# Interleaving the tail of one pass with the convolution and pooling loop of the next

## What was changed

The tail no longer stands between the passes. Tile i of pass p-1's tail is multiplied behind iteration i of pass p's first loop, with tail_fa of tile i-1 and tail_fb of tile i-2; the last two steps (tail_fa 7, tail_fb 6 and 7) come ahead of the merge loop. The reload of wo at a new sequence moves from the first loop into the merge loop, two steps to a chunk. The last pass's tail stays at the end.

```diff
--- before.py
+++ after.py
@@ -709,12 +709,16 @@
             prep_norm(0, t)
             prep_back_raw(t)
         setup_b()
-        pend = []
-
-        def run_pend(n):
-            for _ in range(n):
-                if pend:
-                    pend.pop(0)()
+        def tail_step(pp, i):
+            if 0 <= i < 8:
+                tail_mm(pp, i)
+            if 0 <= i - 1 < 8:
+                tail_fa(pp, i - 1)
+            if 0 <= i - 2 < 8:
+                tail_fb(pp, i - 2)
+
+        def seq_of(pp):
+            return (pp * TP) // SEQ
 
         for p in range(NPASS):
             nxt = p + 1 < NPASS
@@ -722,11 +726,7 @@
                 g = i // 2
                 if i % 2 == 0:
                     pool_A(p, g)
-                    if i == 0:
-                        conv_chunk(p, i, hook1=lambda: (run_pend(2), pool_chain(p, g, 0)),
-                                   hook2=lambda: (run_pend(1), pool_chain(p, g, 1)))
-                    else:
-                        conv_chunk(p, i, hook1=lambda: pool_chain(p, g, 0), hook2=lambda: pool_chain(p, g, 1))
+                    conv_chunk(p, i, hook1=lambda: pool_chain(p, g, 0), hook2=lambda: pool_chain(p, g, 1))
                 else:
                     pool_B(p, g)
                     if i == 7 and nxt:
@@ -734,7 +734,14 @@
                     conv_chunk(p, i)
                 if p == 0 and i == 1:
                     setup_gate()
+                if p > 0:
+                    tail_step(p - 1, i)
                 drain_pool_work(2)
+            if p > 0:
+                tail_step(p - 1, 8)
+                tail_step(p - 1, 9)
+                if seq_of(p) != seq_of(p - 1):
+                    load_wo(seq_of(p))
             if nxt:
                 prep_norm(p + 1, 0)
             for j in range(8):
@@ -745,19 +752,10 @@
                     if j + 1 < 8:
                         prep_norm(p + 1, j + 1)
                     prep_back(p + 1, j)
-                drain_pool_work()
+                drain_pool_work(2)
             drain_pool_work(16)
-            tail_mm(p, 0)
-            tail_mm(p, 1)
-            tail_fa(p, 0)
-            for t in range(6):
-                tail_mm(p, t + 2)
-                tail_fa(p, t + 1)
-                tail_fb(p, t)
-            pend.extend([lambda p=p: tail_fa(p, 7), lambda p=p: tail_fb(p, 6), lambda p=p: tail_fb(p, 7)])
-            if nxt and ((p + 1) * TP) % SEQ == 0:
-                load_wo(((p + 1) * TP) // SEQ)
-        run_pend(len(pend))
+        for i in range(10):
+            tail_step(NPASS - 1, i)
         P.final_wait("sp")
         P.emit()
     assert len(order) == NCH
```

## The program it belongs to

```python
h = rmsnorm(x, norm_g[l]) * (1.0 + scale[:, None, :]) + shift[:, None, :]
z = h @ w_in[l] + b_in[l]
a_v, a_g, b_B, b_C, b_v, b_g, m_a, m_b = split_cols(z)
y_a = multiscale_pool_residual(a_v, pool_w[l]) * pool_scale[l] * jax.nn.silu(a_g)
o_a = y_a @ w_out_a[l]
y_b = b_B * causal_depthwise_conv(b_C * b_v, conv_w[l], conv_b[l]) * jax.nn.silu(b_g)
o_b = y_b @ w_out_b[l]
merged = jax.nn.sigmoid(m_a) * o_a + jax.nn.sigmoid(m_b) * o_b
x = x + gate[:, None, :] * (merged @ w_o[l])
return rmsnorm(x, final_g)
```

## Where the time went without the edit

| | before |
|---|---|
| time, median of two | 2802.12 us (2800.96 to 2803.29) |
| profiled execution, its time | 2824.79 us |
| profiled execution, span of the slowest core | 2823.2 us |
| spans of the 8 cores | 2791.4 to 2823.2 us |
| granted TensorE clock of the cores | 0.967 to 0.980 |
| busy, TensorE matmul | 2600.8 us (92%) |
| busy, VectorE | 1333.4 us (47%) |
| busy, ScalarE | 953.2 us (34%) |
| busy, GpSimd | 494.7 us (18%) |
| chain that ended last | TensorE 75%, VectorE 9%, DMA 8%, issue 4%, ScalarE 3% |
| accumulating transfer of x into a tail tile | 64 of 512 KB, median 5.9 us from issue to landing |

### Profiler output for the unedited kernel

The page is one execution under the profiler, slowest core; times in us unless marked ns, Lnnn a source line. Parts: engine busy times, 40 slices in busy tenths (PEclk is TensorE's granted clock), DMA queues, the critical chain, the costliest instruction groups (busy, mean ns, idle before and its releaser), DMA issues.

```text
span 2823.2 us, 36075 instructions; the slowest of 8 cores (2791.4 to 2823.2 us)
## 1 busy us (share of the span) xinstructions
PE 2600.8 (92%) x12256; PEld 1178.0 (42%) x12256; DVE 1333.4 (47%) x2324; ACT 953.2 (34%) x1305; POOL 494.7 (18%) x779
## 2 busy tenths in 40 slices
PE   0689998999979999999989999899998999989995
PEld 0334443444434444444434444344443444434442
DVE  1356435563356633654355733545325663355523
ACT  2312443224422353323442244322443225432212
POOL 0013211111112311111112221111111331111110
PEclk9989999999999999999999999888998999999998
DMA  8345657456665566545675556644557556564544
GB/s 161 68 62 85 109 104 151 75 80 107 116 134 83 94 112 123 106 74 97 112 155 81 83 110 107 138 61 64 105 106 149 86 86 114 103 120 72 75 75 120
DMA packets 125604, 286.61 MB, mean 102 GB/s; under 512 B 14064, under 2 KB 14192, under 8 KB 125040
## 3 DMA queue, kind: packets, MB, share of 16 engines
q0 software_dynamic: 106560, 216.58, 50.5%
q1 hardware_dynamic: 18864, 67.73, 6.9%
HBM read 433.67 MB, written 33.55 MB: 165 GB/s over the span
## 4 chain that ended last, share of the span: by engine, by line
PE 75%; DVE 9%; DMA 8%; issue 4%; ACT 3%; DVEq 0%; ACTq 0%; POOLq 0%; SPq 0%
PE ps_z L467 55%; PE ps_z L484 16%; DMA sb_xn<-x 4%; DMA sb_xt<-x 2%; DMA y<-sb_xn 2%; PE ps_z L597 2%; DVE sb_xn L695 2%; DVE sb_sa L565 1%; DVE sb_r L570 1%; DVE sb_nwt L360 1%; PE ps_z L409 1%; PE ps_z L651 1%; DVE sb_sb L565 1%; ACT sb_xn L673 1%; ACT sb_xnb L685 1%
## 5 line engine op out<-in xcount | busy, mean ns | idle before, releaser
L467 PE MATMUL ps_z<-sb_hT,sb_wsl 128*128 128x512 bf16 x8192 | 1863.0, 388 | 62.9 <-ACT sb_u L546 29.6
L467 PEld LDWEIGHTS ps_z<-sb_hT,sb_wsl 128*128 128x128 bf16 x8192 | 813.9, 100 | 1080.1 <-issue 202.3
L255 POOL DMA_DIRECT2D sb_wsl<-ws x640 | 340.5, 536 | 2000.8 <-PE ps_z L467 1435.3
L620 DVE TENSOR_TENSOR sb_t<-ps_z,sb_t 128x1024 f32<-128x1024 f32 x64 | 78.4, 1225 | 352.7 <-ACT sb_t L618 352.7
L484 PE MATMUL ps_z<-sb_yb,sb_wsl 128*128 128x512 bf16 x1024 | 231.5, 379 | 0.0
L484 PE MATMUL ps_z<-sb_ya,sb_wsl 128*128 128x512 bf16 x1024 | 231.4, 379 | 0.0
L651 PE MATMUL ps_z<-sb_wo,sb_mg 128*128 128x512 bf16 x896 | 194.7, 379 | 0.0
L618 ACT ACTIVATE sb_t<-ps_z,sb_cvec 128x1024 f32<-128x1024 f32 x64 | 71.2, 1113 | 360.5 <-PE ps_z L467 360.5
L350 DVE TENSOR_SCALAR sb_nwt<-sb_nwt 128x1 f32<-128x1 f32 x128 | 19.6, 153 | 352.5 <-ACT sb_xnb L685 187.6
L515 ACT ACTIVATE sb_t<-ps_z,sb_cvec 128x1024 f32<-128x1024 f32 x64 | 71.3, 1113 | 333.0 <-PE ps_z L467 332.9
L508 DVE SCALAR_TENSOR_TENSOR sb_v<-ps_z,sb_cvec,sb_t 128x1024 f32<-128x1024 f32 x64 | 82.2, 1284 | 210.4 <-PE ps_z L467 210.3
(11 more groups left out here) (76 smaller groups left out, 1737.3 us busy)
## 6 DMA issues: line engine op xcount, KB each, us to landing
sb_wsl<-ws POOLq DMA_DIRECT2D x640, 256.0 KB, 4.0
sb_xt<-x SPq DMA_DIRECT2D x64, 512.0 KB, 4.7
sb_xn<-x POOLq DMA_DIRECT2D x64, 512.0 KB, 5.9
y<-sb_xn SPq DMA_DIRECT2D x64, 512.0 KB, 4.6
sb_wo<-wo POOLq DMA_DIRECT2D x32, 256.0 KB, 4.1
sb_ya<-adaw POOLq DMA_DIRECT2D x1, 2048.0 KB, 19.9
sb_yb<-adaw POOLq DMA_DIRECT2D x1, 2048.0 KB, 34.7
sb_mg<-adaw POOLq DMA_DIRECT2D x1, 2048.0 KB, 55.0
```

The source lines that it names most:

```text
L255: lambda e, dst=dst, src=src: e.dma_start(out=dst[:].rearrange("p k n -> p (k n)"), in_=src),
L467: ins = e.matmul(Z[zb][:, sblk * 512:(sblk + 1) * 512], w[:, k, :], hT[hb][:, k, sblk * 512:(sblk + 1) * 512], start=(k == 0), stop=(k == 7))
L620: P.op("dve", lambda e: e.tensor_tensor(out=t2[:], in0=Z[zob][:], in1=t2[:], op=ALU.mult), reads=[bZ[zob], bT2[ti]], writes=[bT2[ti]])
```

## Timing with the edit

Change in run time: -1.6%.

| | before | after |
|---|---|---|
| time, median | 2802.12 us | 2757.84 us |
| ratio to before, 95% interval | | 0.9836 [0.98, 0.9871] |
| profiled execution, its time | 2824.79 us | 2758.16 us |
| span of the slowest core | 2823.2 us | 2756.6 us |
| spans of the other seven cores | 2791.4 to 2820.0 us | 2742.8 to 2754.8 us |

The kernel is 44.3 us (1.6%) faster. The profiled core of before ended some 30 us behind the cores of the other die, so the two pages' busy times overstate the gain. The ratio and its interval come from more executions than the two behind 2802.12 us; the two medians alone give 0.984.

The account below looks back on a forecast made before the run. The prediction took TensorE to bound the kernel (2600.8 of 2823.2 us busy). Its terms gave 2802 - 125 + 73 = 2750 us, stated as 2755 us, between 2718 and 2792 us.

Parts of the forecast that it names:

- 125 us taken away: All savings at pass boundaries: 63 us, 24 us at line 597, about 4 us for the merged tile, 34 us of slow matmuls.
- 73 brought back: New losses: 28 us for hT's eviction, 27 us for a late bank, 18 us of slow matmuls.
- the bank that comes late: Head of the merge: tile 7's square waits some 7 us for its transfer, freeing a bank about 4 us late; 27 us.
- 18 us of slow matmuls: After both kinds of new gap, hT's eviction and the late bank, slow matmuls may cost 18 us.
- the eviction of hT: End of a pass: the next matmul needs all of hT and waits about 4 us, seven times, 28 us.
- the merged tile: About 4 us of TensorE's wait for the merged tile was to be saved.
- all 62.9 us of idle at the projections: TensorE idle at line 467, read as pass-boundary waits from PSUM freed late; 63 us to be saved.
- doubt about the clock: The sum 2750 was stated as 2755 us because the clock term rests on one boundary.
- 34 us were put down for slow matmuls: Matmuls after the old boundary gaps: 8.75 us for 32 where 7.07 is usual, about 4.8 us in all, seven times.
- 24 of the 25 us at the pooling matmuls: Line 597: 24 us of wait go, since a tail tile now stands between the pooling chain and its use.
- the squares wait for the accumulating transfer: Old tail at seven boundaries: ScalarE's squares wait, VectorE queues, PSUM is freed late; 62.9 and 25.3 us of TensorE idle.
- The rival: VectorE frees a bank 3.5 us late in each of 56 inserted tiles, 196 us: 2946 us; chance of slower 0.06.

## Looking back

### Why the time fell by 1.6%, and where the prediction was right

**The cause.** Before, the tail of a pass (its output stage, eight tiles of 128 tokens) ran eight tiles back to back at 3.45 us each on TensorE, but a tile's way through ScalarE, the accumulating transfer, VectorE and the store took 5.3 us a tile and more, so ScalarE copied the last tile out 15 us after TensorE had finished it. Banks, and then the pooling chain of the next pass, came late, and TensorE stood idle some 12 us and lost 4 to 5 us more to slow matmuls at each of seven boundaries. After the change a tile comes every 24 to 26 us, and those waits are gone: 56 us of wait for banks at the projections and 24 us at the pooling matmuls. About 52 us of new waits came in their place (25.9 us for ScalarE's last eviction of hT before a pass, 25.8 us for a bank at the head of the merge loop), with slow matmuls behind them, and 44.3 us remain (2802.12 to 2757.84 us).

**The sum.** The forecast was 2755 us, from 125 us taken away and 73 brought back. Measured give-backs: with the closing steps of the tail moved behind the first merge chunk the changed kernel took 39.9 us less (27 was forecast for the bank that comes late, plus about half of 18 us of slow matmuls), and with one tail tile put ahead of the next projections, and its weights reloaded early enough, 34.5 us less (28 was forecast for the eviction of hT, plus the other half). Together that is 74.4 us if the two add, which was not run in one kernel. Then 44.3 + 74.4 = 118.7 us were taken away. Row by row the traces give nearly the same: 55.9 us of waits at the projections, 23.9 at the pooling matmuls, 4.0 for the merged tile and 34.6 of slow matmuls are 118.4. The wait for hT had been read off the first merge chunk's transposes, whose eviction ended 4.6 us after them, as if they were the pass's last; behind the last ones of the pass, in the kernel before, it ended 3.6 us after, so the size held.

**A term that was wrong.** The forecast counted all 62.9 us of idle at the projections as boundary waits. 7.1 us of it is a single wait for a memset at 103 us, at the kernel's start, and it is there unchanged after. Without it the 125 us would have been 118. The row of TensorE's idle time names it apart ("DVE sb_u L541 7.1"), and the count of that wait, one, shows that it is no boundary wait. The sum came to 2750, and 5 us were added for doubt about the clock; that addition and this error nearly cancel, so a forecast within 3 us is in part luck.

**Slow matmuls.** 34 us were put down for slow matmuls after the old gaps, seven times the 4.8 us of the one boundary that was read. Read over all seven (from the tail's end to the second group of pooling matmuls, less the idle time, less what as many undisturbed matmuls take, 38.15 us for 176), the core that was profiled first lost 34.6 us, and the other seven cores 27 to 32, so that one boundary was a fair sample. The same kind of loss behind the new gaps was put at 18 us; with the closing steps moved and with the tile put ahead 13.4 and 14.0 us of it went, together 27. This is the term of the sum that was sized too small. TensorE's listed waits fell by 31 us and its slow matmuls by about 8, against the 16 forecast; some 5 us of the 44.3 are not accounted for.

**A reason that was not needed.** 24 of the 25 us at the pooling matmuls were taken away because a tail tile now stands between the pooling chain and its use. The size held: 1.4 us are left, and they lie in the first pass, ahead of any tail. But with one tail tile put ahead of the next projections none stands there in the first iteration, and the pooling matmuls still followed 112 projection matmuls without a wait. What had made them late, by the traces, is VectorE, which ran the tail's closing steps ahead of the pooling chain.

**A mechanism that was too narrow.** The forecast said that the squares wait for the accumulating transfer and the rest queues behind. Had that been all, leaving the transfer out should have given some 95 us; without it the old kernel still took 2751.86 us, a fall of 48 us only, and its squares came every 5.3 us, held by the scaling of two tiles before; with half of the stores left out it took 2769.89 us, a fall of 30 us; with the transfer gone and four sets of statistics columns 2716.48 us, a fall of 84, and of the 56 us of wait for banks the trace lists 2.8. So three chains overlapped: the transfer, the loop through the statistics columns, and the store. This did not hurt the forecast, because spacing the tiles relieves all three at once, but whoever had worked on the transfer alone could have got half of that at most.

**The rival.** The way to a slower kernel was that VectorE frees a bank 3.5 us late in each of 56 inserted tiles, 196 us; no row gave the 3.5. The inserted tail matmuls have 0.0 us of idle before them, and 0.8 us in all is put down to a late product of VectorE in the convolution. It did not happen.

**What stays open.** The old kernel was not run with the closing steps alone moved; that the 31.8 us left at the pooling matmuls, with the transfer out and four sets of columns, belong to them is read from the trace. The move of the weight reload by itself was not tried either; in the changed kernel TensorE waits nowhere for these weights.

The Trainium skill, page "Perfetto Trace Analysis", section "Identifying Performance Opportunities", says that the same gap repeating on the busiest engine can mean too little SBUF or PSUM for the next tile. Here that held in part: two sets of statistics columns of a few bytes and four tile buffers were among the causes of the gaps at every boundary. Doubling the columns took 35 us off once the transfer was gone; more tile buffers were not tried, but without half of the stores that free them the time fell by 30 us.

### What to carry to other kernels

A stage that is short on the busy engine but long in latency should be spread over a stage that is long on it: compare the time of one tile on the busy engine with the time at which its buffers and small statistics come round again, link by link. Then look at what the old place of that stage was hiding: here the last eviction before the next pass, which one tile left in place covers again, and the last tile's wait, which must not stand ahead of the next stage's work in an in-order queue. And read an idle total by its count before multiplying it: a wait that occurs once is not a boundary wait.

### What the hardware showed that was not expected

The same idle time does not always slow TensorE. In the changed kernel the boundary gap of 3.70 us was followed by a granted clock of 0.52 for 3.5 us, near the lower level of 1.2 GHz, and 1.00 after that. Busy times, granted clock (PEclk), DMA share and GB/s in three stretches:

```profile
743.00:747.40 4.40, 0.79 (x10) 0.50 (x8) 2.48 (x3) 3.91 (x9) 0.53 (x1) 1.00 0.46 80
747.50:751.00 3.50, 3.50 (x9) 1.23 (x10) 0.00 (x0) 0.00 (x0) 0.00 (x0) 0.52 0.00 0
751.00:768.00 17.00, 17.00 (x81) 7.69 (x79) 7.03 (x14) 4.68 (x5) 2.64 (x5) 1.00 0.41 63
```

In the kernel with the closing steps behind the first merge chunk the same gap of 3.70 us at the first boundary left it at 1.00:

```profile
414.00:419.10 5.10, 1.43 (x13) 0.78 (x11) 2.68 (x5) 3.91 (x9) 0.53 (x1) 1.00 0.65 95
419.10:422.50 3.40, 3.37 (x16) 1.59 (x17) 0.00 (x0) 0.00 (x0) 0.00 (x0) 1.00 0.00 0
```

At that kernel's other six boundaries the 96 matmuls behind the same gap took 22.57 to 23.65 us, where 20.88 is usual in the loop. It is not the kernel that makes the difference: in the changed kernel the profiled core took 23.63 us for the 96 matmuls behind its first boundary's gap, and core 5 the usual time:

```profile
419.92 20.88 PE L467 MATMUL ps_z<-sb_hT,sb_wsl 128*128 128x512 bf16 x96 [3.70 <-ACT sb_hT L416]
```

The Trainium skill, page "TensorE: Matmul & The Clock Gate", section "Part 1: The HAM clock gate", says that the engine's clock is throttled by default, that activity releases it, and that the number of slow matmuls varies from run to run. The traces agree with the last two: the clock rose from 0.52 to 1.00 while matmuls ran, and the same gap cost 2.75 us on one core and nothing on another; what the clock is by default no run here shows. So the price of a gap is its idle time plus, most of the time, some 1.7 to 2.8 us of slow matmuls.
